# Prompt attention on one core: the order in which its eight row tiles are taken

## The diff under test

The row tiles are taken in the order 7, 0, 6, 1, 5, 2, 4, 3 in place of 0 to 7. Inside a tile nothing changes: "s" comes ahead of "cw". What went by the number of the tile and means its turn (rings of two, semaphore counts) goes by its place in the order, `turn_of(i)`. What means the data (key tiles, mask, gates, columns of the output) stays with the tile's number. The diff, with hunks left out that only put `turn_of(i)` for `i` in the choice of a ring's half:

```diff
--- before.py
+++ after.py
@@ -550,11 +550,16 @@
             return 16 * 4 * (k % 3 == 2) + 16 * sum(4 if CSEQ[q] == 0 else NPG for q in range(k % 3, k + 1, 3))
 
 
-        UNITS_A = [(i, kind) for i in range(PT) for kind in ("s", "cw")]
+        ROW_TILES = (7, 0, 6, 1, 5, 2, 4, 3)
+        UNITS_A = [(i, kind) for i in ROW_TILES for kind in ("s", "cw")]
         NU = len(UNITS_A)
 
         def key_tiles(i, br):
             return list(range(max(0, i - WINDOW // P) if br else 0, i + 1))
+
+        def turn_of(i):
+
+            return ROW_TILES.index(i)
 
         def score_steps(u):
 
@@ -635,7 +640,7 @@
             ss = [("S", n, s) for s in score_steps(n)] if n < NU else []
             vs = [("V", n - 1, s) for s in value_steps(n - 1)] if n >= 1 else []
             if n == 0:
-                order.append(("q", 0, None))
+                order.append(("q", ROW_TILES[0], None))
             for j in range(max(1, len(ss))):
                 if n + 1 < NU and UNITS_A[n + 1][1] == "s" and j == len(ss) - 1:
                     order.append(("q", UNITS_A[n + 1][0], None))
@@ -882,7 +887,7 @@
             for n in range(NPG):
                 load_page(0, n, numbers[n])
             numbers = batch_pages(1)
-            for t in range(PT):
+            for t in ROW_TILES:
                 sp.wait_ge(sem("turn_in"), turn_no["q", t, None] + 1)
                 for n in (2 * t, 2 * t + 1):
                     load_page(1, n, numbers[n])
@@ -1059,9 +1064,9 @@
                 i, kind = UNITS_A[u]
                 if kind == "s":
                     continue
-                pool.wait_ge(sem("pa_w"), (HG + 1) * i + (1 if s == "c" else s[1] + 2))
+                pool.wait_ge(sem("pa_w"), (HG + 1) * turn_of(i) + (1 if s == "c" else s[1] + 2))
                 if s == "c":
-                    nc.gpsimd.tensor_tensor(pc_r[i % 2], pc_r[i % 2], spread(c8[:, 1, :], 2, NCMP_P), ALU.mult).then_inc(sem("pa_scp"), 1)
+                    nc.gpsimd.tensor_tensor(pc_r[turn_of(i) % 2], pc_r[turn_of(i) % 2], spread(c8[:, 1, :], 2, NCMP_P), ALU.mult).then_inc(sem("pa_scp"), 1)
                 else:
                     w = P * len(key_tiles(i, 1))
                     for g in range(KVH):
@@ -1426,9 +1431,10 @@
             def q_copy(e):
                 f = turn_no[e]
                 act.wait_ge(sem("turn_in"), f + 1)
-                if e[1] >= 2:
-                    act.wait_ge(sem("pa_s"), scored(no_s[2 * (e[1] - 2) + 1, (1, HG - 1)]))
-                nc.scalar.activation(qt[e[1] % 2], shaped(banks[5 + f % 2], HG, P), ACT.Copy, scale=HD ** -0.5).then_inc(sem("turn_out"), 1)
+                n = turn_of(e[1])
+                if n >= 2:
+                    act.wait_ge(sem("pa_s"), scored(no_s[2 * (n - 2) + 1, (1, HG - 1)]))
+                nc.scalar.activation(qt[n % 2], shaped(banks[5 + f % 2], HG, P), ACT.Copy, scale=HD ** -0.5).then_inc(sem("turn_out"), 1)
 
             def v_copy(e):
                 f, st = turn_no[e], no_v[e[1], e[2]]
...
@@ -1455,7 +1461,7 @@
                                      accum_out=psum_[:, br, h:h + 1]).then_inc(sem("pa_p"), 1)
 
             def tile_out(i):
-                act.wait_ge(sem("pa_o"), no_v[last_v(2 * i + 1)[1:]] + 1)
+                act.wait_ge(sem("pa_o"), no_v[last_v(2 * turn_of(i) + 1)[1:]] + 1)
                 nc.scalar.activation(mixed[:, 0:HP, i * P:(i + 1) * P], shaped(banks[7], HP, P), ACT.Copy).then_inc(sem("pa_evac"), 1)
 
             done = None
...
@@ -2208,17 +2214,17 @@
                 _, u, s = e
                 i, kind = UNITS_A[u]
                 if kind == "s" and s[1] == 0:
-                    pe.wait_ge(sem("pa_scd"), HG * (i + 1))
+                    pe.wait_ge(sem("pa_scd"), HG * (turn_of(i) + 1))
                 if s == "c":
-                    pe.wait_ge(sem("pa_scp"), (HG + 1) * i + 1)
+                    pe.wait_ge(sem("pa_scp"), (HG + 1) * turn_of(i) + 1)
                 elif kind == "cw" and s == value_steps(u)[1]:
-                    pe.wait_ge(sem("pa_scp"), (HG + 1) * (i + 1))
+                    pe.wait_ge(sem("pa_scp"), (HG + 1) * (turn_of(i) + 1))
                 for g in range(KVH):
                     b = turn_bank(turn_no[e] + g)
                     for hh in range(HG):
                         h = head_of(hh, g)
                         if s == "c":
-                            ins = nc.tensor.transpose(b[0:NCMP_P, hh * P:(hh + 1) * P], pc_r[i % 2][:, h, :], ident)
+                            ins = nc.tensor.transpose(b[0:NCMP_P, hh * P:(hh + 1) * P], pc_r[turn_of(i) % 2][:, h, :], ident)
                         else:
                             c0 = column_of(u, s, hh, g)
                             ins = nc.tensor.transpose(b[:, hh * P:(hh + 1) * P], (pb_w if s[0] else pb_s)[:, h, c0:c0 + P], ident)
@@ -2229,8 +2235,8 @@
                 i, kind = UNITS_A[u]
                 st = no_v[u, s]
                 first = kind == "s" and s[1] == 0
-                if first and i >= 1:
-                    pe.wait_ge(sem("pa_evac"), i)
+                if first and turn_of(i) >= 1:
+                    pe.wait_ge(sem("pa_evac"), turn_of(i))
                 pe.wait_ge(sem("turn_out"), turn_no[e] + 2)
                 for g, half in enumerate(HALVES):
                     w = ptb[2 * (st % 2) + g]
@@ -2908,9 +2914,9 @@
                 s0 = strip_start(x)
                 dve.wait_ge(sem("pa_s"), scored(x) - int(two_pieces(x)))
                 if s == "c":
-                    if i >= 2:
-                        dve.wait_ge(sem("turn_in"), turn_no["V", 2 * (i - 2) + 1, "c"] + 2)
-                    pc = pc_r[i % 2]
+                    if turn_of(i) >= 2:
+                        dve.wait_ge(sem("turn_in"), turn_no["V", 2 * (turn_of(i) - 2) + 1, "c"] + 2)
+                    pc = pc_r[turn_of(i) % 2]
                     for g in range(KVH):
                         sc = shaped(psum[:, s0[g]:s0[g] + HG * NCMP_P], HG, NCMP_P)
                         ins = tt(pc[:, HG * g:HG * (g + 1)], sc, spread(cmp_add[:, i, :], 1, HG), ALU.add)
@@ -2940,10 +2946,10 @@
                 i, kind = UNITS_A[u]
                 x = no_s[u, s]
                 if s == "c":
-                    pc = pc_r[i % 2]
+                    pc = pc_r[turn_of(i) % 2]
                     dve.wait_ge(sem("pa_p"), exps[x + 1])
-                    if i >= 1:
-                        dve.wait_ge(sem("pa_scp"), (HG + 1) * (i - 1) + 1)
+                    if turn_of(i) >= 1:
+                        dve.wait_ge(sem("pa_scp"), (HG + 1) * (turn_of(i) - 1) + 1)
                     summed = mark(nc.vector.tensor_reduce(c8[:, 1, :], pc, AX.X, ALU.add))
                     reach(summed)
                     link(nc.vector.reciprocal(c8[:, 1, :], c8[:, 1, :]))
```

More of the change, by code:

```diff
@@ L1446, in exp_strip @@
                 if s == "c":
-                    nc.scalar.activation(pc_r[i % 2], pc_r[i % 2], ACT.Exp).then_inc(sem("pa_p"), 1)
+                    nc.scalar.activation(pc_r[turn_of(i) % 2], pc_r[turn_of(i) % 2], ACT.Exp).then_inc(sem("pa_p"), 1)
                     return
@@ L2185, in scores @@
                             c0 = s0[g] + hh * NCMP_P
-                            ins = mm(psum[:, c0:c0 + NCMP_P], qt[i % 2][half, hh, :], kc_all[half, 0, 0:NCMP_P])
+                            ins = mm(psum[:, c0:c0 + NCMP_P], qt[turn_of(i) % 2][half, hh, :], kc_all[half, 0, 0:NCMP_P])
                 elif not two_pieces(x):
@@ L2190, in scores @@
                     for g, half in enumerate(HALVES):
-                        ins = mm(psum[:, s0[g]:s0[g] + P * len(ks)], qt[i % 2][half, hh, :], ktp[half, br, ks[0] * P:(ks[-1] + 1) * P])
+                        ins = mm(psum[:, s0[g]:s0[g] + P * len(ks)], qt[turn_of(i) % 2][half, hh, :], ktp[half, br, ks[0] * P:(ks[-1] + 1) * P])
                 else:
@@ L2201, in scores @@
                                 out, keys = shaped(out, 2, P), shaped(keys, WINDOW // P + 1, P)[:, 0::WINDOW // P, :]
-                            ins = mm(out, qt[i % 2][half, hh, :], keys)
+                            ins = mm(out, qt[turn_of(i) % 2][half, hh, :], keys)
                         if piece == 1:
```

## What the kernel has to compute

```python
def prompt_attention(q, kvs, gates, lp):
    kc, vc, c_end = compress_blocks(kvs[0], lp['cmp_pe'], lp['cmp_w'])
...
# in nsa_query_block
    s_c = jnp.einsum('bqghd,bngd->bghqn', qg, kc.astype(f32))
    p_c = masked_softmax(s_c, c_end[None, :] <= q_pos[:, None])
    o_c = jnp.einsum('bghqn,bngd->bqghd', p_c, vc.astype(f32))
...
    p_s = masked_softmax(s_s, (k_pos <= q_pos[:, None])[:, :, None])
    o_s = jnp.einsum('bghqk,bgqkd->bqghd', p_s, g_kv[..., 1, :])
...
    p_w = masked_softmax(s_w, (dist >= 0) & (dist < WINDOW) & (w_pos[None, :] >= 0))
    o_w = jnp.einsum('bghqk,bkgd->bqghd', p_w, win_kv[:, :, 1].astype(f32))
    o = g[..., 0:1] * o_c + g[..., 1:2] * o_s + g[..., 2:3] * o_w
```

## Baseline

| | |
|---|---|
| time, median of 3 | 2077.33 us (2076.68 to 2078.94) |
| profiled execution, its own time | 2084.04 us |
| its span | 2082.4 us |
| TensorE busy in the span | 1974.7 us, 95% |
| VectorE busy | 1217.6 us, 58% |
| ScalarE busy | 615.6 us, 30% |
| GpSimd busy | 658.9 us, 32% |
| first transpose of queries (L2163) of prompt attention | 782.8 us |
| ScalarE's last copy of the stage (L1459) | 1060.9 us |

### One profiled run, no edit

The page is one execution under the profiler, slowest core; times in us unless marked ns, Lnnn a source line. Parts: engine busy times, 40 slices in busy tenths (PEclk is TensorE's granted clock), DMA queues, the critical chain, the costliest instruction groups (busy, mean ns, idle before and its releaser), DMA issues.

```text
span 2082.4 us, 39692 instructions
## 1 busy us (share of the span) xinstructions
PE 1974.7 (95%) x15956; PEld 1234.9 (59%) x15956; DVE 1217.6 (58%) x2486; ACT 615.6 (30%) x1428; POOL 658.9 (32%) x766
## 2 busy tenths in 40 slices
PE   8999999988888897999998999999999999999999
PEld 6445666788886784444444445656566565747473
DVE  4375564366664447777655447946465655656473
ACT  5004553233332125666644222101010101111020
POOL 3000000243432001211203004556565656555561
PEclk9999999999998998999999999999999999999999
DMA  7001012201014722000036511111111111111112
GB/s 226 1 0 26 25 31 85 84 5 24 5 25 104 203 62 58 11 6 6 6 122 204 172 37 41 41 41 41 41 41 41 41 41 41 41 41 41 41 41 86
DMA packets 96916, 115.90 MB, mean 56 GB/s; under 512 B 32251, under 2 KB 68028, under 8 KB 96670
## 3 DMA queue, kind: packets, MB, share of 16 engines
q1 hardware_dynamic: 90718, 101.82, 15.7%
q10 hardware_dynamic: 4480, 7.34, 1.2%
q0 software_dynamic: 1536, 4.20, 0.6%
HBM read 104.75 MB, written 12.64 MB: 56 GB/s over the span
## 4 chain that ended last, share of the span: by engine, by line
PE 83%; DVE 8%; ACT 4%; issue 3%; DMA 1%; ACTq 0%; POOL 0%; SPq 0%; POOLq 0%; DVEq 0%
PE psum L1599 43%; PE psum L1602 33%; PE psum L2224 2%; PE psum L2108 1%; ACT arena L1454 1%; PE psum L2281 1%; ACT arena L1440 1%; DVE arena L3109 1%; DVE arena L2937 1%; DVE arena L2963 1%; DVE arena L3080 1%; DVE arena L3069 1%; PE psum L1947 0%; DVE arena L3082 0%; DMA arena<-in_w_in_dram 0%
## 5 line engine op out<-in xcount | busy, mean ns | idle before, releaser
L1599 PE MATMUL psum<-arena 64*64 64x64 f32 (+16 forms) x11020 | 1029.1, 300 | 69.3 <-issue 26.7
L1599 PEld LDWEIGHTS psum<-arena 64*64 64x64 f32 (+6 forms) x11020 | 589.6, 144 | 413.2 <-issue 226.4
L1602 PE MATMUL psum<-arena 128*128 128x272 f32 (+1 forms) x2464 | 753.1, 467 | 6.3 <-DVE arena L3109 5.4
L1602 PEld LDWEIGHTS psum<-arena 128*128 128x128 f32 x2464 | 459.4, 190 | 298.8 <-issue 216.2
L3131 DVE TENSOR_TENSOR arena<-arena,psum 128x512 f32<-128x512 f32 x224 | 153.9, 687 | 217.0 <-PE psum L1602 216.1
L3109 DVE TENSOR_TENSOR arena<-arena,psum 128x272 f32<-128x272 f32 x328 | 141.7, 434 | 100.2 <-PE psum L1602 97.5
L1561 ACT ACTIVATE arena<-psum 128x272 f32<-128x272 f32 x64 | 25.4, 397 | 544.7 <-PE psum L1602 544.7
L1031 POOL TENSOR_TENSOR arena<-arena 128x512 f32<-128x512 f32 x17 | 21.6, 1270 | 361.2 <-DVE arena L2773 361.2
L1098 POOL TENSOR_TENSOR arena<-arena 128x544 f32<-128x544 f32 x49 | 65.8, 1342 | 165.0 <-PE psum L1602 165.0
L1440 ACT ACTIVATE arena<-psum 128x512 f32<-128x512 f32 (+1 forms) x148 | 80.6, 596 | 69.9 <-PE psum L2224 61.5
L1025 POOL TENSOR_TENSOR arena<-arena 128x256 f32<-128x256 f32 x82 | 61.6, 752 | 119.0 <-PE psum L1599 118.8
(11 more groups left out here) (326 smaller groups left out, 2018.4 us busy)
## 6 DMA issues: line engine op xcount, KB each, us to landing
arena<-in_w_up_dram SPq DMA_DIRECT2D x7, 2048.0 KB, 8.2
arena<-in_w_down_dram SPq DMA_DIRECT2D x7, 2048.0 KB, 7.7
arena<-in_cache_slc_kv_dram SPq DMA_DIRECT2D x96, 128.0 KB, 2.6
arena<-in_cache_cmp_kv_dram SPq DMA_DIRECT2D x72, 128.0 KB, 3.6
arena<-in_x_prompt_dram SPq DMA_DIRECT2D x16, 512.0 KB, 13.9
arena<-in_cache_cmp_kv_dram ACTq DMA_DIRECT2D x56, 128.0 KB, 3.6
arena<-in_w_in_dram SPq DMA_DIRECT2D x13, 512.0 KB, 3.8
arena<-in_w_in_dram SPq DMA_DIRECT2D x2, 2048.0 KB, 19.4
```

Source lines behind the costliest of these rows:

```text
L1599: return nc.tensor.matmul(out, lhsT, rhs, start=start, stop=stop)
L1602: return nc.tensor.matmul(out, lhsT, rhs, start=start, stop=stop, skip_group_check=True)
```

## A guess before measuring

It took the larger of TensorE's and VectorE's time to bound each selected slot. Small tiles +20, large tiles -7 and the tail -2 gave about +11 us; it took +9, so 2086 us, range 2078 to 2093.

## Measured

Slower: a run takes 1.5% more time than it did.

| | before | after |
|---|---|---|
| median of the timed runs | 2078.14 us (2076.68 to 2082.65, 4 runs) | 2111.28 us (2107.26 to 2115.72, 4 runs) |
| span of the profiled execution | 2082.4 us | 2107.2 us |
| prompt attention: first transpose of queries to the first transpose of the next stage | 278.9 us | 311.8 us |

The changed kernel takes 1.0149 times the time of before (95% interval 1.0131 to 1.0168), some 33 us more by the medians. The stage alone is 32.9 us longer in the traces; the two spans differ by only 24.8 us, because everything ahead of the stage, which is the same program, happened to end 5.7 us earlier in the profiled execution of after, and what follows it took 2.4 us less. So the stage is the place to look at.

The account below looks back on a forecast made before the run.

Parts of the forecast that it names:

- Small tiles +20 us: Selected slots of tiles 0 to 3: six value steps each, from about 8, 9, 11, 13 to 14, 15, 16, 17 us.
- the way to a faster kernel that I named: Small first tiles' hand-offs, under long value work, save more; stage about 271 us, kernel 2070; over 0.2% faster, chance 0.10.
- Large tiles -7 us: Selected slots of tiles 4 to 7: from 16, 19, 20, 21 to 15, 17, 18, 20 us, bound by VectorE.
- The tail -2 us: End of prompt attention: the last lone value steps go from six to five, saving 2 us.
- The compressed and window slots keep their own partners: Prompt attention outside the selected slots: these slots keep the partners they had; no time was added for them.
- The clock may take back what the hand-offs save: Prompt attention: a few of some 20 us of hand-offs saved; low clock through tile 7's lone scores may cancel that.

## Review

### Why the prediction was wrong

The prediction was 2086 us, +9, in a range of 2078 to 2093; measured were 2111 us, +33. The direction and half of the mechanism were right, and the size was far off.

The main cause, by the number: the selected units of tiles 4 to 7 (each from its first maximum to the compressed strip behind it) took 82.5 us before, with 23 value steps of the unit ahead interleaved, and 82.8 us after, with 9, while those of tiles 0 to 3 went from 38.9 us with 9 value steps to 60.0 us with 24. The old order hid value steps in the waits of units that are long in any case: TensorE was busy 73.2 of the 82.5 us, and 55.0 of the 82.8 after. The new one moved fourteen of them out, into units in which TensorE pays each, and the large units gained nothing from it, as their loop through three engines left little to gain and TensorE's clock fell in the longer waits.

- **Small tiles +20 us: right.** I took six value steps of 2.03 us and the scores, 14 to 17 us for each tile. They took 14.0, 14.7, 15.3 and 16.0 us, +21.1 in all, and TensorE was busy throughout. So the way to a faster kernel that I named, small units that gain from the long value work beside them, did not show.
- **Large tiles -7 us: this step failed.** I took the larger of TensorE's and VectorE's busy time for each, 15 to 20 us after the change, "bound by VectorE now" (my figures add up to -6). The units took 17.7, 19.9, 21.1 and 24.2 us, +0.3 in all. The larger busy times did fall, from 73.2 to 62.6 us, but the time above them grew from 9.3 to 20.2. What sets these units is one head's loop through three engines: scores, mask and maximum, two exponentials, and the next scores, which need the PSUM banks that the exponentials read. It shows three ways. Cutting VectorE's scaling to one column took 3.6 us of its busy time from tile 6's unit and shortened the unit by 0.8 us. With TensorE kept busy by extra transposes, a head of tile 7 took 4.90 us, and 4.89 to 4.90 with the scaling cut as well. And doing the first group's exponential twice, on an engine with 40% idle, lengthened the units of tiles 7, 6 and 5 by 4.3, 4.3 and 2.6 us at an unchanged clock. As TensorE's scores are in the loop, its clock is too, which it would not be in a unit bound by VectorE: 24.2 us for tile 7 at 0.63 and 20.6 at 0.98, with the waits filled. At 0.98 to 1.00 tiles 6, 5 and 4 took 19.6, 18.8 and 17.7 us with three, four and four value steps (the first two with the order 0, 7, 1, 6, 2, 5, 3, 4). By these the four units would take 76.7 us at the full clock, an estimate: 5.8 less than before. So my -7 would have come out near by luck, from lengths 6 to 7 us too short both before and after, had the clock stayed; the lower clock took some 6 us back.
- **The tail -2 us: right in kind.** The lone value steps went from six to five, at 2.03 us each; the gain is inside the figure of the next point.
- **"The compressed and window slots keep their own partners": true, and yet wrong as a claim of no cost; in microseconds this is the largest miss.** Outside the selected units the stage grew by 11.5 us, with the shorter tail already in it, where I had -2. Of this 2.4 us is the wait for tile 7's first, larger strip (5.0 us from the first transpose to the first maximum, 2.6 before). Most of the rest goes with the clock: a large unit leaves TensorE waiting, the clock falls, and the next stretch begins at the lower one. From the compressed strip of tiles 4, 5 and 6 to the next tile's first maximum the clock was 1.00 before and 0.93 after. Two longer stretches after, from the compressed strip of tile 5 to that of tile 2, and from tile 4's to tile 3's (length, busy us of TensorE, its weight loads, VectorE, ScalarE and GpSimd, then clock, DMA share and GB/s):

```profile
...
951.92:991.10 39.18, 37.26 (x214) 18.59 (x216) 23.88 (x62) 25.43 (x59) 7.94 (x9) 0.96 0.03 8
1023.76:1062.55 38.79, 36.09 (x202) 17.68 (x204) 25.44 (x62) 25.19 (x57) 7.92 (x9) 0.96 0.03 8
...
```

The same two in the kernel with TensorE's waits in the large units filled by extra transposes:

```profile
...
949.26:986.82 37.56, 35.64 (x214) 17.95 (x216) 23.89 (x62) 25.32 (x59) 7.98 (x9) 1.00 0.03 8
1020.96:1058.11 37.15, 34.46 (x202) 16.89 (x204) 25.44 (x61) 25.09 (x57) 7.95 (x9) 1.00 0.03 8
...
```

The clock is 1.00 there and each stretch takes 1.6 us less, for the same work. The same edit left the stretches behind tiles 7 and 6 as they were (40.7 and 39.5 us, at 0.92 and 0.96). Where the scaling was cut to one column, the stretch from tile 6's to tile 1's went from 39.5 us at 0.96 to 38.0 at 1.00, and, with the waits filled too, the one from tile 7's to tile 0's from 40.65 us at 0.93 to 37.84 at 1.00; a part of these may be the scaling's and not the clock's. Together that is up to 7.6 us.
- **"The clock may take back what the hand-offs save": too small on both sides.** I set the two against each other for a net of -2 us. Shown directly, with the waits filled, the lower clock cost 3.6 us in tile 7's lone unit and 1.6 in each of two stretches behind large units; with the estimates above it is up to some 14 us. And the hand-offs, of which I said the new order may save a few of some 20 us, are just what it exposed: the time of the large units above their largest busy time grew by 10.9 us, lower clock included. No row showed the 20 us.
- **The start with tile 7 alone** is not the main cause: with sizes simply falling, 7 to 0, which begins with the same lone unit of 24.2 us, the kernel took 2086.92 us (1.0033 times before) and the stage 20.8 us less than with the alternation. With the alternation begun by tile 0 it took 2108.97 us (1.0133 times).

Not settled: the clock's exact share. Filling TensorE's waits raised the clock in tile 6's unit but left its length, and in tiles 5 and 4 the units grew; the lengths at the high clock without that filling come from another order of the tiles. A wider set of PSUM banks for the strips, which would open the loop, was not tried; all eight banks are in use.

### What to carry to other kernels

Ahead of a reordering, measure how long a unit takes with little and with much beside it; read the granted clock of both beside the lengths, since here 21.1 us with six value steps at 1.00 and 21.1 us with two at 0.84 looked like one fixed length. Where a unit is longer than every engine's busy time in it, look for a loop through several engines: what is interleaved with it costs little up to the loop's length, and at the full clock taking it out gave 1.5 to 2 us for two or three steps of 2.03 us. Put filler work beside the units with the longest loops, not beside the shortest units, where it is paid in full. A slot's bound is the largest of the engines' busy times and of the loop through the buffer that is reused, and the last is found in the timeline, by following one buffer from writer to last reader, not in a table of busy shares. If TensorE is in the loop, so is its clock.

### What the runs showed of the hardware

Once TensorE's waits had been filled with transposes that no one reads, a head of tile 7 took 4.90 us where it took about 6.0: eight score matmuls ran in 2.26 us in place of 3.15 to 3.40, with the unit's granted clock at 0.98 in place of 0.63. In all 200 useless transposes made the stage 2.9 us shorter, though the units of tiles 5 and 4 grew by 4 us together. So where a matmul is in a loop, the lower clock is paid though the engine is far from full: in tile 7's lone unit after, TensorE was busy for 12.3 of 24.2 us. The lower clock outlasts the waits: behind the large units of tiles 6, 5 and 4 the next stretch, in which TensorE was busy for 20.1 to 23.5 us of 22.8 to 24.8, had 0.93. With the waits filled it had 1.00 behind tiles 5 and 4, with 1.6 us less of time, and still 0.93 behind tile 6. "The Trainium skill" (TensorE: Matmul & The Clock Gate, HAM oscillation — how this bites in real kernels) describes a clock that falls again and again in TensorE's waits on DMA; the trace agrees in kind, with 0.63 in that unit, where the waits were on ScalarE.
